# The first branch projection as block products, and differential attention's steps moved

## The diff under test

The first branch is projected by `project_branch(0, h)` too, with the counters of all three branches shifted by one branch. Its row sums and the weight sums of its first half go on VectorE's list between steps of memory attention ("M"), ahead of the second part of gate chunk 1; the weight sums of its second half go one step later. VectorE then combines the blocks with `combine_branch`. Three functions of VectorE's list are moved up in the file for that, with their text otherwise the same. Separately, the steps 1 to 9 of differential attention ("DA") that lay in the projection ckv2 become steps 1 to 7 there; steps 8, 9 and 10 follow the first, third and fifth matmul of ckv3, and the transposes of the linear attention's output follow the fifth in place of the third.

```diff
 # TensorE
-                name, c = f"wb{n}{h}", 2 * (n - 1) + h
+                name, c = f"wb{n}{h}", 2 * n + h
...
             for h in range(2):
-                project_t("wb0", YT[:, 0:4, :], k=4, a=512 * h, key=f"wb0{h}")
+                project_branch(0, h)
...
-            project("ckv2", R2T, after=spread("DA", 1, 10))
-
-            def turn_gla():
-                attend("DA", 10)
-                pe.wait_ge(mix_ready, 1)
-                for t in range(TT):
-                    turn(2 * t + 1, ("mix", t, 1))
-
-            project("ckv3", R2T, after=lambda done, total: turn_gla() if done == 3 else None, last_width=256)
+            project("ckv2", R2T, after=spread("DA", 1, 8))
+
+            def end_da(done, total):
+                if done in (1, 3, 5):
+                    attend("DA", 8 + done // 2, 9 + done // 2)
+                if done == 5:
+                    pe.wait_ge(mix_ready, 1)
+                    for t in range(TT):
+                        turn(2 * t + 1, ("mix", t, 1))
+
+            project("ckv3", R2T, after=end_da, last_width=256)
 # ScalarE
-            soften("DA", 0, 9)
+            soften("DA", 0, 8)
...
             drain_mem2("ckv2", R3v, 0)
-            soften("DA", 9)
+            soften("DA", 8)
 # VectorE
             attention("M", 4, 5)
+            branch_row_sums(0)
+            branch_weight_sums(0, 0)
             gate_blocks(1, range(1, 2))
-            attention("M", 5)
+            attention("M", 5, 6)
+            branch_weight_sums(0, 1)
+            attention("M", 6)
             gate_blocks(1, range(2, 4))
...
-                    if n == 0:
-                        dve.wait_ge(gate_tanh, h + 1)
-                        bank = wait_full(dve, key)
-                        v.scalar_tensor_tensor(out=dst, in0=TH[h], scalar=1.0, in1=bank[:, :], op0=ALU.add,
-                                               op1=ALU.mult).then_inc(free_sem(key), 1)
-                        continue
                     combine_branch(n, h, tmp)
                     dve.wait_ge(gate_tanh, 2 * n + h + 1)
+                    if n == 0:
+                        link(v.scalar_tensor_tensor(out=dst, in0=TH[h], scalar=1.0, in1=tmp, op0=ALU.add, op1=ALU.mult))
+                        continue
```

More of the change, by code:

```diff
@@ L753, in project_branch @@
                     if y_sum:
-                        pe.wait_ge(branch_sums, 4 * (n - 1) + y_sum)
+                        pe.wait_ge(branch_sums, 4 * n + y_sum)
                     for j in range(2):
@@ L2071, in combine, with branch_weight_sums @@
                         wait_drained(dve, name)
+            def branch_weight_sums(n, h):
+                c = 2 * n + h
+                dve.wait_ge(slot_landed[slot_no[chunk_at[f"wb{n}"]]], landed_value[chunk_at[f"wb{n}"]])
+                w11, w12, w21, w22 = branch_quarters(n, h)
+                s_a, s_b, s_21, s_12 = (S_y[h][:, i] for i in range(4))
+                v.tensor_tensor(s_a, w21, w22, ALU.add).then_inc(branch_w_sums, 1)
+                dve.wait_ge(branch_w_sums, 4 * c + 1)
+                v.tensor_tensor(s_b, s_a, w11, ALU.subtract).then_inc(branch_w_sums, 1)
+                v.tensor_tensor(s_21, w11, w21, ALU.subtract).then_inc(branch_w_sums, 1)
+                dve.wait_ge(branch_w_sums, 4 * c + 2)
+                v.tensor_tensor(s_12, w12, s_b, ALU.subtract).then_inc(branch_w_sums, 1)
@@ new lines, in branch_row_sums @@
+            def branch_row_sums(n):
+                y = branch_rows(n)
+                wait_drained(dve, ("O", first_unit["ABM"[n]] + len(units["ABM"[n]]) - 1))
+                v.tensor_tensor(T_y[:, 0], y[0][1], y[0][0], ALU.subtract).then_inc(branch_sums, 1)
+                dve.wait_ge(branch_sums, 4 * n + 1)
+                v.tensor_tensor(T_y[:, 1], y[1][1], T_y[:, 0], ALU.subtract).then_inc(branch_sums, 1)
+                v.tensor_tensor(T_y[:, 2], y[1][1], y[0][1], ALU.subtract).then_inc(branch_sums, 1)
+                dve.wait_ge(branch_sums, 4 * n + 2)
+                v.tensor_tensor(T_y[:, 3], T_y[:, 1], y[1][0], ALU.subtract).then_inc(branch_sums, 1)
@@ new lines, in combine_branch @@
+            def combine_branch(n, h, T):
+                name, c = f"wb{n}{h}", 2 * n + h
+                low, high = (PAIR[0], PAIR[1]) if h else (ACC[acc_no[name, half] % 2] for half in ("low", "high"))
+                out = T.rearrange("p (i j t q) -> p i j t q", i=2, j=2, t=TT)
+                o11, o12, o21, o22 = (out[:, i, :, t, :] for i in range(2) for t in range(TT))
+                m1, m2, m5, m6 = (low[:, 256 * i:256 * i + 256].rearrange("p (j q) -> p j q", j=2) for i in range(4))
+                m7, m4, m3 = (high[:, 256 * i:256 * i + 256].rearrange("p (j q) -> p j q", j=2) for i in range(3))
+                dve.wait_ge(branch_products, 3 * c + 1)
+                link(v.tensor_copy(o21, m1))
+                ins = v.tensor_tensor(o11, m2, o21, ALU.add)
+                if h:
+                    ins.then_inc(aux_free[0], 1)
+                dve.wait_ge(branch_products, 3 * c + 2)
+                link(v.tensor_tensor(o21, m6, o21, ALU.add))
+                v.tensor_tensor(o12, m5, o21, ALU.add)
+                dve.wait_ge(branch_products, 3 * c + 3)
+                link(v.tensor_tensor(o22, m7, o21, ALU.add))
+                ins = v.tensor_tensor(o21, o22, m4, ALU.subtract)
+                if h:
+                    ins.then_inc(aux_free[2], 1)
+                v.tensor_tensor(o22, m5, o22, ALU.add).then_inc(aux_free[1] if h else free_sem((name, "low")), 1)
+                wait_full(dve, name)
+                v.tensor_tensor(o12, m3, o12, ALU.add).then_inc(free_sem(name), 1)
+                wait_drained(dve, name)
@@ L2328, in _ @@
                     tmp = R4[:, 0:1024]
-                    key = f"wb{n}{h}"
-                    if n == 0:
-                        dve.wait_ge(gate_tanh, h + 1)
-                        bank = wait_full(dve, key)
-                        v.scalar_tensor_tensor(out=dst, in0=TH[h], scalar=1.0, in1=bank[:, :], op0=ALU.add,
-                                               op1=ALU.mult).then_inc(free_sem(key), 1)
-                        continue
                     combine_branch(n, h, tmp)
                     dve.wait_ge(gate_tanh, 2 * n + h + 1)
+                    if n == 0:
+                        link(v.scalar_tensor_tensor(out=dst, in0=TH[h], scalar=1.0, in1=tmp, op0=ALU.add, op1=ALU.mult))
+                        continue
                     link(v.scalar_tensor_tensor(out=tmp, in0=TH[h], scalar=1.0, in1=tmp, op0=ALU.add, op1=ALU.mult))
```

## What the kernel has to compute

```python
# first block: three attention outputs, gated and projected
ys = stack([o_a * silu(z_a), o_b * silu(z_b), o_m * silu(z_m)])       # 3 x 256 x 512
branch = einsum('nbsw,nwd->nbsd', ys, w_branch)                       # 512 -> 1024 for each branch
merged = einsum('bsnd,nbsd->bsd', sigmoid(gate_logits), branch)
x = x + merged @ w_out
# second block: differential attention (4 heads x 2 tiles of 128 queries), gated linear attention, w_o,
p = probs(q1, k1) - lam * probs(q2, k2);  da = rmsnorm(p @ v)
# cross attention, whose keys and values are projected from the memory
kv = rmsnorm(mem) @ w_ckv                                             # 1024 -> 2048, in 4 chunks: ckv0 to ckv3
# and a mixture of 32 experts, all of whose weights are read
```

## Where the time went without the edit

| | |
|---|---|
| time, median of 3 runs (lowest, highest) | 1090.35 us (1089.58, 1092.8) |
| profiled execution: its time, its span | 1090.95 us, 1089.2 us |
| TensorE matmul busy | 916.4 us, 84% |
| VectorE, ScalarE, GpSimd busy | 439.2, 170.2, 251.5 us |
| chain that ended last | PE 65%, DMA 26%, DVE 4% |
| DMA | 291.45 MB, mean 268 GB/s |

### One profiled run, no edit

The page is one execution under the profiler, slowest core; times in us unless marked ns, Lnnn a source line. Parts: engine busy times, 40 slices in busy tenths (PEclk is TensorE's granted clock), DMA queues, the critical chain, the costliest instruction groups (busy, mean ns, idle before and its releaser), DMA issues.

```text
span 1089.2 us, 12786 instructions
## 1 busy us (share of the span) xinstructions
PE 916.4 (84%) x5113; PEld 572.1 (53%) x5113; DVE 439.2 (40%) x1039; ACT 170.2 (16%) x378; POOL 251.5 (23%) x366
## 2 busy tenths in 40 slices
PE   8999999999999999999999997666575665574757
PEld 4774487889999878864545663121222121131312
DVE  4747836662678737858544333010101000010101
ACT  2123223431001022013213230000000000000000
POOL 3634044044865949920000000000000000000000
PEclk9999999999999999999999999878788888697889
DMA  8536242232555254525437869999999999999996
GB/s 314 186 126 222 82 150 84 100 127 80 180 187 214 80 187 176 178 78 194 155 129 269 319 241 395 428 427 429 425 430 426 428 427 428 428 427 429 426 422 270
DMA packets 66249, 291.45 MB, mean 268 GB/s; under 512 B 9159, under 2 KB 13070, under 8 KB 53390
## 3 DMA queue, kind: packets, MB, share of 16 engines
q1 hardware_dynamic: 59616, 205.91, 49.6%
q10 hardware_dynamic: 6574, 84.70, 18.3%
HBM read 289.56 MB, written 1.05 MB: 267 GB/s over the span
## 4 chain that ended last, share of the span: by engine, by line
PE 65%; DMA 26%; DVE 4%; another core or an unknown queue 2%; ACT 1%; issue 1%; SPq 0%; DVEq 0%; ACTq 0%
DMA ring<-in_w_e_up_dram 13%; PE ACC L558 12%; PE ACC L716 10%; DMA BIG<-in_w_e_up_dram 9%; PE PAIR L1190 8%; PE ACC L713 7%; PE ACC L573 6%; PE ACC L597 5%; DMA PJ<-in_w_e_up_dram 4%; PE ACC L1068 3%; PE PAIR L608 2%; PE PAIR L1221 2%; PE ACC L757 1%; PE PAIR L757 1%
## 5 line engine op out<-in xcount | busy, mean ns | idle before, releaser
L1465 POOL TENSOR_TENSOR ring<-ring 128x256 f32<-128x256 f32 x272 | 212.4, 811 | 154.6 <-PE ACC L713 72.0
L1190 PE MATMUL PAIR<-ring,R 128*32 128x512 f32 x400 | 132.2, 715 | 41.2 <-DMA BIG<-in_w_e_up_dram 21.1
L2597 DVE SCALAR_TENSOR_TENSOR GB<-GB,PAIR 128x512 f32<-128x512 f32 x8 | 5.5, 687 | 229.9 <-ACT GB L1872 229.9
L1190 PE MATMUL PAIR<-BIG,R 128*32 128x512 f32 x176 | 66.0, 754 | 20.7 <-DMA PJ<-in_w_e_up_dram 20.7
L1190 PE MATMUL PAIR<-R 128*32 128x512 f32 x176 | 59.6, 696 | 26.4 <-DMA ring<-in_w_e_up_dram 11.5
L558 PE MATMUL ACC<-ring,BIG 128*128 128x512 f32 (+2 forms) x192 | 78.1, 559 | 0.5 <-DVE R L2422 0.5
L1221 PE MATMUL PAIR<-ring,BIG 128*32 128x512 f32 x160 | 61.0, 705 | 18.7 <-DMA R<-in_w_e_down_dram 11.0
L1190 PE MATMUL PAIR<-SQE,R 128*32 128x512 f32 x112 | 62.0, 717 | 17.3 <-DMA ring<-in_w_e_up_dram 10.0
L573 PE MATMUL ACC<-BIG,ring 128*128 128x256 f32 (+1 forms) x336 | 75.8, 382 | 0.6 <-DVE R L2067 0.6
L1190 PEld LDWEIGHTS PAIR<-ring,R 128*32 128x32 f32 x400 | 31.2, 129 | 74.6 <-issue 74.6
L573 PEld LDWEIGHTS ACC<-BIG,ring 128*128 128x128 f32 (+1 forms) x336 | 61.3, 186 | 12.2 <-issue 3.1
(11 more groups left out here) (407 smaller groups left out, 1498.2 us busy)
## 6 DMA issues: line engine op xcount, KB each, us to landing
ring<-in_w_in_dram SPq DMA_DIRECT2D x20, 2048.0 KB, 7.8
ring<-in_w_e_gate_dram SPq DMA_DIRECT2D x8, 2048.0 KB, 39.4
ring<-in_w_e_gate_dram ACTq DMA_DIRECT2D x6, 2048.0 KB, 27.9
ring<-in_w_e_up_dram SPq DMA_DIRECT2D x5, 2048.0 KB, 42.4
ring<-in_w_e_up_dram ACTq DMA_DIRECT2D x5, 2048.0 KB, 24.2
ring<-in_w_ckv_dram SPq DMA_DIRECT2D x4, 2048.0 KB, 8.0
R<-in_w_e_gate_dram ACTq DMA_DIRECT2D x4, 2048.0 KB, 28.5
PJ<-in_w_e_down_dram SPq DMA_DIRECT2D x4, 2048.0 KB, 41.1
```

Source lines behind the costliest of these rows:

```text
L1190: mm = nc.tensor.matmul(bank[r, :], M_xt[:, k, r], w[e][:, k, :], start=(k == 0), stop=(k == KD - 1))
L1465: ins = g.tensor_tensor(out[:, k, :], a[:, k, :], b[:, k, :], op)
```

## On the chip

About level: a run takes 0.16% more time than it did.

The changed kernel takes 1092.14 us (median of 20 runs, 1091.37 to 1095.46) against 1090.49 us for the kernel before in runs beside it. The ratio is 1.0016, 95% interval 1.0010 to 1.0022: slower by about 1.7 us, which is within 0.3% and yet clear of the measurement's noise.

A forecast was written before the change was run, and what follows sets the result against it. TensorE was taken to set the pace until about 640 us, then saturated DMA transfers of expert weights. About +0.3 us (first branch) and -0.3 us (differential attention) summed to no change: 1090.4 us, range 1088.3 to 1093.0 us.

The forecast's parts named there:

- No change within 0.3%, at 1090.4 us: Whole kernel: time stays at 1090.4 us, range 1088.3 to 1093.0 us; chance 0.84 of staying within 0.3%.
- the sum that gave zero: Whole kernel: about +0.3 us from the first branch and about -0.3 us from differential attention, zero within either term's uncertainty.
- The block products remove 1.5 us: First branch projection on TensorE: seven block products take 12.5 us in place of 13.98 us, 1.5 us off the path.
- VectorE holds a drain back and TensorE waits 1 to 3 us, most likely 1.8: Memory attention's third output: sums on VectorE delay its drain by 1.3 to 3.4 us; TensorE waits, most likely 1.8 us.
- the 4.5 to 6.5 us reckoned: VectorE before the third memory attention output's drain: 1.7 us of row sums and 2.8 to 4.8 us of weight sums.
- the bad case: Weight sums all at 1.21 us, both output drains and gate's banks late: TensorE loses some 5 us, time 1094 us.
- the net of this part: First branch: TensorE's wait for the late drain less the block products' saving, about +0.3 us.
- The moved steps gain 0.3 us: Differential attention in the two projections: a shorter wait for probabilities, less what comes back later, net about -0.3 us.
- 0.7 us would come back before the last transposes: End of differential attention: last output after the fifth product group, not the third, gives the head norm less cover, costing 0.7 us.
- most of the 1.0 us wait for the probabilities would go: Differential attention in the two projections: fewer steps in the first remove most of TensorE's 1.0 us wait for normalised probabilities.
- A microsecond on TensorE is at most about a microsecond at the end: After about 640 us, saturated DMA brings expert weights; a microsecond won earlier on TensorE moves their start by at most about that.

## Afterwards

### Why the prediction was right, and where its terms were wrong

The main cause of the outcome: eight weight sums that the block products need were put on VectorE's list ahead of two drains (readings of a result bank, which free it) that TensorE waits for. The two waits, 1.18 and 0.88 us, held TensorE's starts back by 2.46 us, against 1.23 us that the block products saved. With the block products alone the kernel was some 0.9 us slower than before; with the weight sums moved behind those drains it was some 1.6 us faster, at 1088.8 us. The whole change with its weight sums moved in that way took no longer than the kernel before (0.0 us, −1.0 to 1.0), against +1.7 us (1.1 to 2.4) as it was made. The differential attention's moved steps cost TensorE another 1.0 us.

- **No change within 0.3%, at 1090.4 us: held**, as 1092.14 us lies in the range of 1088.3 to 1093.0 us. The shift was a real one all the same, +1.7 us (1.1 to 2.4), and the sum that gave zero was wrong in two terms. That the time lies in the range is owed to the range's width and not to the terms: every kernel run here, from 1088.8 to 1092.1 us, lies in it.
- **The block products remove 1.5 us: the right mechanism, a little too large.** The whole product had been taken at its busy time of 13.98 us; from its start to the next product's it was 13.81 us. The blocks took 12.58 us in the same measure in the changed kernel, 1.23 us less, and 12.51 us with the weight sums behind the drains, 1.30 us less.
- **VectorE holds a drain back and TensorE waits 1 to 3 us, most likely 1.8: right, but one wait was left out of the likely sum.** The sums ahead of that drain took 4.8 us (247.25 to 252.02 us), within the 4.5 to 6.5 us reckoned. The third output of memory attention was drained late and TensorE waited 1.18 us, near the low end. The sum stopped there. Behind it four more sums, at 0.78 to 1.21 us each, held the release of the gate chunk's bank, for 0.88 us. In TensorE's starts the two make 2.46 us. The prediction knew this wait and kept it for the bad case alone. VectorE had no slack left after the first batch: from 247.25 us until the gate chunk's last drain at 258.69 us it had no idle time at all. So the net of this part was +1.2 us and not +0.3 us.
- **The moved steps gain 0.3 us: the step that failed.** That 0.7 us would come back before the last transposes, as the last output came two matmuls later, was measured at 0.73 us; with the last three steps one matmul apart it was gone. That most of the 1.0 us wait for the probabilities would go also held (0.3 us stayed). But the sum had no term for one place where the new schedule has less cover, that is, fewer matmuls for TensorE while the other engines prepare a step. From the last pair of scores to the transposes two steps on, VectorE and ScalarE needed 6.2 us (511.70 to 517.93 us before, 513.97 to 520.19 us after). Seven steps spread evenly over the sixteen matmuls of ckv2, with the eighth behind the first matmul of ckv3, leave three matmuls there, where nine steps had left four, and the wait, for the transposes' bank by the profile, grew from 0.5 to 1.4 us. With 0.7 us gained and 0.9 and 0.7 us lost, the steps cost TensorE 1.0 us where 0.3 us was to be won.
- **A microsecond on TensorE is at most about a microsecond at the end: not contradicted.** The whole change cost TensorE 2.2 us up to w_o and 1.7 us (1.1 to 2.4) in time; the block products with their weight sums behind the drains won 1.2 us there and 1.6 us (0.7 to 2.6) in time. The intervals are too wide for a closer test. With the moved steps alone, 0.9 us lost on TensorE met −0.1 us (−1.0 to 0.9) in time. What became of it there stays open.

### What to carry to other kernels

Where an engine's list is worked in order, a helper's cost is also what stands behind it, not only its length: put work that is needed late behind the drains that another engine waits for now, and split it if only its first piece is needed soon (here the block products went from 0.9 us lost to 1.6 us won). Idle time on the engine is slack once; the second batch finds it used up, so add the delays along the whole list up to the last release. When steps are spread evenly, check the interval whose latency does not shrink (here 6.2 us behind the last pair of scores, before and after) and give it its cover first.

### What the runs showed of the hardware

A sum of two on-chip tensors of 128x512 float32 took 0.69 us on VectorE in the changed kernel while GpSimd was idle, and 0.78 to 1.22 us while GpSimd summed. (In the kernel before, the first such sum beside a busy GpSimd took 0.69 us too, at 284.14 us, and later ones 1.10 to 1.21 us.) GpSimd pays as well: its twelve sums of the next gate chunk took 8.51 us in the kernel before, with only drains on VectorE beside them, 10.88 us in the changed kernel and 11.53 us with the weight sums behind the drains. The kernel before shows the same one gate chunk later: a GpSimd sum took 0.73 us on average from 279.7 to 284 us, beside drains, and 1.17 us from 284.9 to 290 us, beside VectorE's sums for the second branch. The kernel before, at the twelve sums:

```profile
251.27 8.51 POOL L1465 TENSOR_TENSOR ring<-ring 128x256 f32<-128x256 f32 x12 [2.96 <-PE ACC L713]
```

The block products alone, with the weight sums behind the drains:

```profile
251.12 11.53 POOL L1465 TENSOR_TENSOR ring<-ring 128x256 f32<-128x256 f32 x12 [2.96 <-PE ACC L713]
```

VectorE's drains, which read one operand from TensorE's bank, kept their 0.41 to 0.43 us in the same time. The Trainium skill, "GPSIMD Engine Reference", section "Specifications", says that GpSimd shares its on-chip memory interfaces with VectorE and contends with VectorE instructions that have two inputs in that memory; the traces agree in both directions, 0.69 to 1.22 us on one side and 8.51 to 11.53 us on the other. On GpSimd it cost TensorE nothing here: among the waits of TensorE's matmuls from 200 to 640 us in the changed kernel none is for GpSimd.
